# A gated conformer/gMLP layer on 8 cores: x loaded by one queue, the mixing bias spread by a matmul, and parts of the middle moved by a tile or more

## The chip, the cores and the metric

The kernel runs on the 8 cores of one Trainium2 chip. The metric is the device time in microseconds (us) of the slowest core, as a median of several executions; lower is better. Every core computes 128 of the 1024 prompt positions and one of the 8 sample sequences of 4 tokens. The cores exchange nothing.

## The reference

```python
h = _rmsnorm(x, g_mix)
z = h @ w_in + b_in            # [GLU 2*1024 | u, v 2*1536 | gates 2*1024]
glu = a_lin * sigmoid(a_gate)
ya = depthwise_causal_conv(concat(conv_prev, glu), conv_w, conv_b)     # width 31
ya = silu(layernorm(ya)) @ w_a_out
new_conv = conv_in[:, -30:]                                            # an output
u, v = split(gelu(zb));  v = layernorm(v)                              # v is an output
mixed = einsum('gts,bnsgc->bntgc', tril(w_s), v) + b_s                 # 8 groups, 128x128
yb = (u * mixed) @ w_b_out
m = sigmoid(g_a) * ya + sigmoid(g_b) * yb
x = x + m @ w_o
x = x + square(relu(rmsnorm(x) @ w_ff1)) @ w_ff2                       # 1024 -> 4096 -> 1024
x = x + sigmoid(rmsnorm(x) @ w_ple_gate + b) * (p @ w_ple)
y = rmsnorm(x)
```

All data are float32.

## The kernel before, in words

Activations lie feature-major: a tile is 128 features by 132 positions (162 in stage A, which also needs the 30 positions ahead). Each output tile j is a chain of matmuls over the tiles of its input (the depth). The stages run in the order A (16 tiles, the GLU), V (12, j = 16 to 27), U (12, j = 28 to 39), GATES (16, j = 40 to 55), B, AO, PE, O, F1, F2, G. SyncE (SP) streams 79 chunks of 1 MB of weights (chunk c, 16 blocks of 128x128) through a ring of 8 slots.

Some chunks are *native*: TensorE reads float32 from the ring (line 506). The others are *split*: ScalarE (ACT) writes a rounded high part (`w_hi`, line 705), VectorE (DVE) writes the float16 rest (`w_lo`, `low_half`, line 1076), and TensorE multiplies both (lines 531 and 539). Chunks 3 to 7 (tiles 6 to 15), 24 and 25 (tiles 48 to 51) and most of the later stages are split.

No scheduler works here: every engine's program is written out by hand, with semaphores. The order of the small work between the tiles is set by tables. `AUX_AT` says ahead of which tile TensorE does each small product: the mean and the variance of v (`v_mean`, `v_var`), the turning of v to token-major (`turn0` to `turn2`), the four products with the mixing matrices (`mix0` to `mix3`), the mean and the variance of the convolution (`c_mean`, `c_var`). These use two PSUM banks in turn, so one of them waits until the one two places ahead in the list `AUX` has been read. `TURN_AT` and `C_SQUARE_AT` say after which tile ScalarE copies the turned v out and squares the centred convolution.

VectorE does most of the depthwise convolution in single taps (`taps_of`, line 1068), as filler between what others wait for; GpSimd (POOL) and ScalarE do three of the eight tiles. The sum over the finished convolution (`sum_tiles(conv, ...)`, line 1014 for `total`) feeds `c_mean`; the taps must all be done for it. Ahead of the first real matmul TensorE does `WARM_UP` = 20 matmuls of 128 columns. The mixing bias `b_s` is loaded by a DMA that repeats the same 4 KB for all 128 partitions (`bs_p`).

## Time and profile before

| | |
|---|---|
| median of the runs | 291.63 us |
| the profiled execution | 291.53 us |
| its span, slowest core (core 3) | 289.8 us |
| spans of the eight cores | 288.3 to 289.8 us |
| granted TensorE clock, mean by core | 0.993 to 0.998 |

The span runs from the first to the last instruction of one core; the execution's own time is 1.7 us longer. Times in the rows are counted from the start of the span. A matmul in float32 appears as two records, so "x16" is eight matmuls.

### The profile page before, as it was taken

The page shows a single profiled execution, that of the slowest core. Times are in us where ns is not written, and L with a number is a line of the kernel's source. Part 1 is how long each engine was busy: PE and PEld are TensorE (multiplying, and loading weights), DVE is VectorE, ACT ScalarE, POOL GpSimd, SP SyncE. Part 2 cuts the span into 40 slices and gives each one's busy share as a digit, 9 for nine tenths or more (in the row PEclk, how much of TensorE's full clock was granted, in tenths as well). Part 3 has the DMA queues.
Part 4 walks back from the last instruction along what each step waited for, and adds up shares of the span by engine and source line. Part 5 has one row for each costly group of instructions (what it writes and reads, how often), then busy time and mean ns, then how long its engine had stood idle before and what let it go on. Part 6 is the DMA issues. An engine that isn't in the chain of part 4 may idle for free.

```text
span 289.8 us, 6698 instructions; the slowest of 8 cores (288.3 to 289.8 us)
## 1 busy us (share of the span) xinstructions
PE 278.7 (96%) x2634; PEld 271.8 (94%) x2634; DVE 253.9 (88%) x503; ACT 205.2 (71%) x413; POOL 95.0 (33%) x116
## 2 busy tenths in 40 slices
PE   8799999999899998999999999999999999999992
PEld 8798999999899998999999999999999999999991
DVE  1579999999999797989469989999999999994884
ACT  3446799997959725968057794867769688875383
POOL 1082355986690032001135460332625110120000
PEclk9999999999999999999999999999999999999999
DMA  6999999999999999999999999999999999997001
GB/s 163 314 331 326 344 338 325 325 254 353 318 331 347 304 341 343 339 297 335 326 344 325 292 337 338 327 334 310 343 337 330 330 339 329 347 345 294 0 2 75
DMA packets 13711, 87.16 MB, mean 301 GB/s; under 512 B 1648, under 2 KB 2416, under 8 KB 3824
## 3 DMA queue, kind: packets, MB, share of 16 engines
q1 hardware_dynamic: 12384, 84.51, 87.9%
q10 hardware_dynamic: 1296, 2.23, 2.9%
q8 instruction: 21, 0.34, 0.5%
q14 instruction: 10, 0.08, 0.1%
HBM read 85.13 MB, written 1.60 MB: 299 GB/s over the span
## 4 chain that ended last, share of the span: by engine, by line
PE 47%; DVE 34%; issue 6%; ACT 6%; POOL 3%; DMA 3%; DVEq 0%; POOLq 0%; ACTq 0%
PE acc L506 19%; PE acc L531 17%; DVE w_lo L1076 16%; PE acc L539 9%; DVE acc L1068 3%; DMA x<-x_in 3%; DVE halves L1273 3%; DVE relu L1278 2%; ACT vn L797 2%; DVE f L1153 1%; DVE vsq L1001 1%; DVE sq L1001 1%; ACT w_hi L705 1%; PE aux L586 1%; POOL h_hl L940 1%
## 5 line engine op out<-in xcount | busy, mean ns | idle before, releaser
L1076 DVE SCALAR_TENSOR_TENSOR w_lo<-weights_ring,w_hi 128x1024 f16<-128x1024 f32 x94 | 116.5, 1277 | 3.0 <-ACT w_hi L705 3.0
L705 ACT ACTIVATE w_hi<-weights_ring 128x1024 fp32r<-128x1024 f32 x94 | 93.6, 1045 | 10.0 <-PE acc L539 6.1
L506 PE MATMUL acc<-h,weights_ring 128*128 128x132 f32 (+1 forms) x608 | 71.1, 276 | 0.0
L506 PEld LDWEIGHTS acc<-h,weights_ring 128*128 128x128 f32 x608 | 70.0, 189 | 0.0
L1068 DVE SCALAR_TENSOR_TENSOR acc<-glu,pt,acc 128x128 f32<-128x128 f32 x145 | 38.3, 342 | 0.0
L531 PE MATMUL acc<-f_hl,w_hi 128*128 128x264 f32 x256 | 35.4, 290 | 0.2 <-DVE f L1153 0.2
L531 PE MATMUL acc<-xg_hl,w_hi 128*128 128x264 f32 x224 | 33.9, 293 | 0.1
L531 PEld LDWEIGHTS acc<-f_hl,w_hi 128*128 128x128 f32 x256 | 32.2, 189 | 0.4 <-POOL f_hl L963 0.4
L963 POOL TENSOR_TENSOR f_hl<-f,f_hl 128x264 fp32r<-128x264 f32 x16 | 19.1, 1195 | 34.1 <-ACT f L866 34.1
L531 PEld LDWEIGHTS acc<-xg_hl,w_hi 128*128 128x128 f32 x224 | 28.8, 189 | 0.3 <-DVE relu L1278 0.3
L736 ACT ACTIVATE prod<-glu,pt 128x128 f32<-128x128 f32 x90 | 28.8, 396 | 0.0
L963 POOL TENSOR_TENSOR xg_hl<-gate_b,xg_hl 128x132 fp32r<-128x132 f32 x16 | 9.9, 616 | 42.3 <-ACT xg_hl L873 39.5
L919 POOL TENSOR_TENSOR prod<-prod 128x1024 f32<-128x1024 f32 (+1 forms) x9 | 20.9, 2326 | 8.2 <-DVE total L1014 4.8
L531 PE MATMUL acc<-h_hl,w_hi 128*128 128x324 f32 (+1 forms) x112 | 19.1, 313 | 0.1
L506 PE MATMUL acc<-gate_b,weights_ring 128*128 128x132 f32 x160 | 19.1, 278 | 0.0
L506 PEld LDWEIGHTS acc<-gate_b,weights_ring 128*128 128x128 f32 x160 | 18.4, 190 | 0.0
L539 PE MATMUL acc<-xg,w_lo 128*128 128x132 f16 x224 | 18.0, 222 | 0.0
L539 PE MATMUL acc<-f,w_lo 128*128 128x132 f16 x256 | 17.9, 221 | 0.0
L865 ACT ACTIVATE f_hl<-relu 128x264 fp32r<-128x264 f32 x16 | 6.7, 418 | 13.5 <-DVE relu L1278 13.5
L531 PEld LDWEIGHTS acc<-h_hl,w_hi 128*128 128x128 f32 x112 | 16.0, 189 | 0.3 <-issue 0.3
L539 PEld LDWEIGHTS acc<-f,w_lo 128*128 128x128 f16 x256 | 15.0, 97 | 0.8
L506 PE MATMUL acc<-conv,weights_ring 128*128 128x132 f32 x128 | 14.6, 276 | 0.0
(153 smaller groups left out, 430.5 us busy)
## 6 DMA issues: line engine op xcount, KB each, us to landing
weights_ring<-weights_in SPq DMA_DIRECT2D x77, 1024.0 KB, 15.1
weights_ring<-first_tiles_in SPq DMA_DIRECT2D x4, 512.0 KB, 9.9
v_out<-v_kept SPq DMA_DIRECT2D x1, 792.0 KB, 18.6
wm<-ws_t_in ACTq DMA_DIRECT2D x1, 512.0 KB, 10.6
bs_p<-bs_p_in ACTq DMA_DIRECT2D x1, 512.0 KB, 19.5
x<-x_in SPq DMA_DIRECT2D x1, 324.0 KB, 4.2
x<-x_in ACTq DMA_DIRECT2D x1, 324.0 KB, 8.0
y_out<-m SPq DMA_DIRECT2D x1, 264.0 KB, 2.1
```

The lines of the kernel that those rows point to most:

```text
L506: last = pe.matmul(bank(j, n), w, operand(k), start=k == 0, stop=k == depth - 1)
L531: pe.matmul(bank(j, 2 * n), w_hi[slot_of(q)][:, at * P:(at + 1) * P], hl(k), start=k == 0, stop=False)
L539: return pe.matmul(bank(j, n), w_lo[slot_of(q)][:, at * P:(at + 1) * P], low(k), start=False, stop=stop)
L705: act.activation(high, raw, ACT.Copy, scale=UP).then_inc(w_hi_done, 1)
L736: made = act.activation(dst, src, ACT.Copy, scale=w)
L797: act.activation(vn[:, k, :], vt[:, k, :], ACT.Identity, scale=col(LNV_G, k), bias=col(LNV_B, k)).then_inc(vn_done, 1)
L865: act.activation(f_hl[:, 2 * p:2 * p + 2, 0, :], two_rows(relu, p), ACT.Square)
L919: pool.tensor_tensor(sums[:, 0:count, :], sums[:, 0:count, :], row[:, 0:count, :], ALU.add).then_inc(side_added, 1)
L963: pool.tensor_tensor(hl[:, :, 1, :], rows, hl[:, :, 0, :].bitcast(F32), ALU.subtract).then_inc(done, 1)
L1068: dve.scalar_tensor_tensor(out=dst, in0=src, scalar=w, in1=row, op0=ALU.mult, op1=ALU.add).then_inc(conv_step, 1)
L1076: dve.scalar_tensor_tensor(out=lower, in0=raw, scalar=UP, in1=high.bitcast(F32), op0=ALU.mult, op1=ALU.subtract).then_inc(w_lo_done, 1)
L1273: dve.tensor_reduce(source, banks.rearrange("p b (s t) -> p b t s", s=2), AX_X, ALU.add).then_inc(summed, 1)
```

## The change

1. SP loads both halves of x, one behind the other; ACT's queue loads the bias instead, as one row of 4 KB.
2. After 16 of its 20 warm-up matmuls TensorE multiplies a column of 1/1024 with that row (two matmuls of 512 columns over one partition), and ScalarE copies the result, times 1024, to `gb`, where the mixing adds it. The repeated load of 512 KB is gone.
3. The load of the taps stands behind chunk 3 of the weights and not behind chunk 2, that of the convolution's state behind chunk 5.
4. VectorE starts the first taps behind the first `w_lo`; 12 taps that stood ahead of the sums over v, and 12 that stood ahead of its root, are done later.
5. `v_var` stands ahead of tile 36 and not 35; the turns and `mix0` and `mix2` stand one tile sooner; `c_mean` is ahead of tile 44 and not 49, `c_var` ahead of 51 and not 53. VectorE's centring and its second sum over the convolution's tiles stand between the mixes.
6. The last rows of the GLU (`window`) are copied aside by GpSimd and stored behind v, at the end of the weights.

```diff
-WARM_UP = 20
+WARM_UP, BS_AT = 20, 16
+TAPS_BEHIND, STATE_BEHIND = 3, 5
-    ["norm1", "v_mean", "v_var", "turn0", "turn1", "turn2", "mix0", "mix1", "mix2", "mix3",
-     "c_mean", "c_var", "norm2", "norm3", "norm4"])}
+    ["norm1", "v_mean", "v_var", "turn0", "turn1", "turn2", "mix0", "c_mean", "mix1", "mix2", "mix3",
+     "c_var", "norm2", "norm3", "norm4"])}
-AUX_AT = {"v_mean": 31, "v_var": 35, "turn0": 42, "turn1": 42, "turn2": 43,
-          "mix0": 44, "mix1": 45, "mix2": 47, "mix3": 48, "c_mean": 49, "c_var": 53,
+AUX_AT = {"v_mean": 31, "v_var": 36, "turn0": 41, "turn1": 41, "turn2": 42,
+          "mix0": 43, "c_mean": 44, "mix1": 45, "mix2": 46, "mix3": 48, "c_var": 51,
...
+            sp.wait_ge(window_moved, 2)
+            sp.dma_start(io["window"], window_kept).then_inc(glu_stored, 16)
...
-            for _ in range(WARM_UP):
+            for n in range(WARM_UP):
+                if n == BS_AT:
+                    pe.wait_ge(bs_row_loaded, 16)
+                    for half in range(2):
+                        last = pe.matmul(acc[:, EARLY_BANKS + half, :], ones_d[0:1, :], bs_row[:, half * 512:(half + 1) * 512], start=True, stop=True)
+                    last.then_inc(bs_spread, 1)
...
+            act.wait_ge(bs_spread, 1)
+            for n in range(2):
+                act.activation(gb[:, 2 * n:KB:3, 0:CHUNK], bs_rows[:, n:GROUPS:2, :], ACT.Copy, scale=float(D)).then_inc(bs_placed, 1)
+            for n, rows in enumerate((slice(0, P // 2), slice(P // 2, P))):
+                act.activation(gb[rows, 1:KB:3, 0:CHUNK], bs_rows[rows, n:GROUPS:2, :], ACT.Copy, scale=float(D)).then_inc(bs_placed, 1)
...
-            act.wait_ge(glu_stored, 16)
+            act.wait_ge(window_moved, 1)
...
+            pool.wait_ge(window_copied, 2)
+            pool.wait_ge(tile_done, GATE_TILES[-1] + 1)
+            pool.tensor_copy(window_aside, window_rows).then_inc(window_moved, 1)
...
+            pool.wait_ge(m_done, KD)
+            pool.wait_ge(window_moved, 1)
+            pool.tensor_copy(window_kept, window_aside).then_inc(window_moved, 1)
...
-            taps_of((0, 1), TAPS - 13)
-            taps_of((3, 4, 5), 14)
+            taps_of((0, 1), TAPS - 8)
+            taps_of((3, 4, 5), 10)
             dve.wait_ge(v_done, KB)
...
-            taps_of((3, 4, 5), 7)
+            taps_of((3, 4, 5), 3)
             inverse("v_var")
...
-            taps_of((3, 4, 5), TAPS - 26)
+            taps_of((3, 4, 5), TAPS - 18)
...
+            dve.wait_ge(window_moved, 2)
             for p in range(KF // 2):
...
             dve.wait_ge(v_stored, 16)
+            dve.wait_ge(glu_stored, 16)
...
-V_SQUARE_AT, V_ROOT_AT, VN_AT, TURN_AT = 31, 34, 37, 41
-GB_HIGH_AT, C_SQUARE_AT = 45, 49
+V_SQUARE_AT, V_ROOT_AT, VN_AT, TURN_AT = 31, 34, 37, 40
+GB_HIGH_AT, C_SQUARE_AT = 45, 44
```

VectorE at the start of stage A's split tiles, before (`h` at the head is the float16 copy of h, `glu<-xa` places the convolution's state, the rows that write `acc` from `glu` are taps, `w_lo` is `low_half`, `a_rows` the sum of a split tile's two products):

```order
L1044 TENSOR_SCALAR h_79<-h 128x1296
L1050 COPY glu<-xa 128x8x30
L1064 TENSOR_SCALAR acc<-glu,pt 128x128 x2
L1068 SCALAR_TENSOR_TENSOR acc<-glu,pt,acc 128x128 x4
L1076 SCALAR_TENSOR_TENSOR w_lo_97<-weights_ring,w_hi_98 128x1024 x2
L1068 SCALAR_TENSOR_TENSOR acc<-glu,pt,acc 128x128 x8
L1076 SCALAR_TENSOR_TENSOR w_lo_99<-weights_ring,w_hi_100 128x1024
```

The same place after:

```order
L1068 TENSOR_SCALAR h_79<-h 128x1296
L1095 SCALAR_TENSOR_TENSOR w_lo_96<-weights_ring,w_hi_97 128x1024 x2
L1083 TENSOR_SCALAR acc<-glu,pt 128x128 x2
L1087 SCALAR_TENSOR_TENSOR acc<-glu,pt,acc 128x128 x2
L1095 SCALAR_TENSOR_TENSOR w_lo_98<-weights_ring,w_hi_99 128x1024
```

The state's placing and six taps no longer stand ahead of the first `w_lo`, and four taps and not eight stand between the second and the third.

TensorE from the tiles of U to the mixes, before (the L506 rows are eight matmuls for each tile; L577 turns v, L586 mixes, L564 are the means):

```order
L564 MATMUL aux<-total,ones_b 128x132
L506 MATMUL acc<-h,weights_ring 128x132 x56
L577 MATMUL aux<-ident,vn 128x128 x8
L506 MATMUL acc<-h,weights_ring 128x132 x8
L577 MATMUL aux<-ident,vn 128x128 x4
L506 MATMUL acc<-h,weights_ring 128x132 x8
L586 MATMUL aux<-wm,v_tok 128x128
L586 MATMUL aux<-wm,v_tok 128x256
L586 MATMUL aux<-wm,v_tok 128x128
L506 MATMUL acc<-h,weights_ring 128x132 x8
L586 MATMUL aux<-wm,v_tok 128x128
```

The same place after:

```order
L576 MATMUL aux<-total,ones_b 128x132
L518 MATMUL acc<-h,weights_ring 128x132 x40
L589 MATMUL aux<-ident,vn 128x128 x8
L518 MATMUL acc<-h,weights_ring 128x132 x8
L589 MATMUL aux<-ident,vn 128x128 x4
L518 MATMUL acc<-h,weights_ring 128x132 x8
L598 MATMUL aux<-wm,v_tok 128x128
L598 MATMUL aux<-wm,v_tok 128x256
L598 MATMUL aux<-wm,v_tok 128x128
L518 MATMUL acc<-h,weights_ring 128x132 x8
L576 MATMUL aux<-total,ones_d 128x132
L518 MATMUL acc<-h,weights_ring 128x132 x8
```

The turns stand five tiles behind `v_var` and not seven, and `c_mean` (ones_d) stands one tile behind the first mix, ahead of the other three.

## Rows read from the trace of the kernel before

**Rows 1.** The page: busy time of each engine, and the DMA engines in 40 slices

```profile
PE 278.7 (96%) x2634; PEld 271.8 (94%) x2634; DVE 253.9 (88%) x503; ACT 205.2 (71%) x413; POOL 95.0 (33%) x116
...
DMA  6999999999999999999999999999999999997001
```

**Rows 2.** Busy time by stretch: PE, PEld, DVE, ACT, POOL, PEclk, DMA share, GB/s

```profile
1.00:5.00 4.00, 3.76 (x17) 3.76 (x18) 0.00 (x0) 1.49 (x2) 0.62 (x4) 1.00 0.75 168
5.00:7.00 2.00, 2.00 (x20) 2.00 (x19) 0.90 (x2) 1.39 (x4) 0.00 (x0) 1.00 0.74 212
...
45.00:70.00 25.00, 25.00 (x225) 25.00 (x224) 24.55 (x91) 23.70 (x79) 19.20 (x19) 1.00 1.00 310
...
170.00:225.00 55.00, 54.89 (x557) 53.57 (x556) 54.26 (x81) 41.47 (x69) 20.93 (x22) 1.00 1.00 331
```

**Rows 3.** TensorE's timeline: start, length, instruction, idle time ahead and its releaser

```profile
1.24 6.59 PE L593 MATMUL aux<-ones_b,ones_d 128*128 128x128 f32 x40 [1.24 <-POOL ones_b L905]
8.77 2.49 PE L506 MATMUL acc<-xg,weights_ring 128*128 128x162 f32 x16 [0.94 <-DMA weights_ring<-first_tiles_in]
11.99 0.54 PE L564 MATMUL aux<-total,ones_d 128*128 128x162 f32 x2 [0.73 <-DVE total L1014]
...
23.63 1.42 PE L531 MATMUL acc<-h_hl,w_hi 128*128 128x324 f32 x8
...
29.14 0.75 PE L539 MATMUL acc<-h,w_lo 128*128 128x162 f16 x8 [0.48 <-DVE w_lo L1076]
...
77.80 0.49 PE L564 MATMUL aux<-total,ones_b 128*128 128x132 f32 x2 [0.80 <-DVE total L1014]
...
115.92 0.49 PE L564 MATMUL aux<-total,ones_d 128*128 128x132 f32 x2 [0.96 <-DVE total L1014]
```

**Rows 4.** Who waited for whom: us in total, times, longest

```profile
PEld aux L577 <- ACT v_tok L801: 0.3, 1, 0.3
```

**Rows 5.** The chain of waits around the mixes: start, length, piece

```profile
96.15 0.88 PE aux L586 x6
97.03 1.80 PE acc L506 x16
```

**Rows 6.** The issue of chunk 3, and its time from issue to landing

```profile
L457 SPq DMA_DIRECT2D weights_ring<-weights_in x1: 640/640/640, 5.0 to 5.0; - x1
...
DMA to landing us min/median/max: 17.4/17.4/17.4
```

**Rows 7.** ACT's high part of chunk 3, on its timeline

```profile
22.43 2.01 ACT L705 ACTIVATE w_hi<-weights_ring 128x1024 fp32r<-128x1024 f32 x2 [2.48 <-DMA weights_ring<-weights_in]
```

**Rows 8.** DVE's timeline: stage A, the taps and root of v, the convolution's sum

```profile
20.25 0.90 DVE L1050 COPY glu<-xa 128x240 f32<-128x240 f32 x1
...
23.52 2.36 DVE L1076 SCALAR_TENSOR_TENSOR w_lo<-weights_ring,w_hi 128x1024 f16<-128x1024 f32 x2
...
65.28 0.98 DVE L1001 TENSOR_TENSOR vsq<-vt 128x792 f32<-128x792 f32 x1 [0.34 <-ACT vt L772]
...
77.66 5.51 DVE L1068 SCALAR_TENSOR_TENSOR acc<-glu,pt,acc 128x128 f32<-128x128 f32 x21
...
84.09 1.81 DVE L1124 TENSOR_TENSOR vt<-vt,rstd 128x1584 f32<-128x1584 f32 x1
...
93.83 0.30 DVE L1014 TENSOR_TENSOR total<-sq 128x132 f32<-128x132 f32 x1
```

**Rows 9.** The page: DMA issues, KB each, us from issue to landing

```profile
v_out<-v_kept SPq DMA_DIRECT2D x1, 792.0 KB, 18.6
...
bs_p<-bs_p_in ACTq DMA_DIRECT2D x1, 512.0 KB, 19.5
x<-x_in SPq DMA_DIRECT2D x1, 324.0 KB, 4.2
x<-x_in ACTq DMA_DIRECT2D x1, 324.0 KB, 8.0
```

**Rows 10.** DVE's timeline: the first gate of stage G

```profile
274.85 0.30 DVE L1317 TENSOR_TENSOR xa<-acc,rstd 128x132 f32<-128x132 f32 x1
```

More of the change, by code:

```diff
@@ L303, in build @@
         window_rows = pe_out.rearrange("p k t -> p (k t)")[:, 0:2 * KD * HIST].rearrange("p (s k t) -> p s k t", s=2, k=KD)
+        window_cols = 2 * KD * HIST
+        window_aside = relu.rearrange("p k t -> p (k t)")[:, 0:window_cols].rearrange("p (s k t) -> p s k t", s=2, k=KD)
+        window_kept = gated[:, KB - KD:, :].rearrange("p k t -> p (k t)")[:, 0:window_cols].rearrange("p (s k t) -> p s k t", s=2, k=KD)
         a = conv
@@ L445, in _ @@
             load_x(sp, 0)
+            load_x(sp, 1)
             for piece in range(2 * PIECEWISE):
@@ L457, in _ @@
                 sp.dma_start(weights[:, c % SLOTS, :], io["weights"][c - PIECEWISE]).then_inc(w_loaded[c % SLOTS], 16)
-                if c == PIECEWISE:
+                if c == TAPS_BEHIND:
                     sp.dma_start(taps[:, :, :], io["taps"]).then_inc(taps_loaded, 16)
+                if c == STATE_BEHIND:
                     sp.dma_start(state_rows, io["state"]).then_inc(hist_loaded, 16)
@@ L708, in _ @@
             act.dma_start(cols[:, :], io["cols"]).then_inc(cols_loaded, 16)
-            load_x(act, 1)
+            act.dma_start(bs_row, io["bs_p"]).then_inc(bs_row_loaded, 16)
             act.wait_ge(const_set, 1)
@@ L782, in _ @@
                     side_products(5)
-                if i == KB - 1:
-                    act.wait_ge(window_copied, 2)
-                    act.dma_start(io["window"], window_rows).then_inc(glu_stored, 16)
             def beside(j):
@@ L1097, in taps_of @@
                         convolve(k, 1)
-            dve.wait_ge(taps_loaded, 16)
-            taps_of((0, 1), 3)
             low_half(0, 0)
             low_half(0, 1)
-            taps_of((0, 1), 4)
+            dve.wait_ge(taps_loaded, 16)
+            dve.wait_ge(bs_placed, 4)
+            taps_of((0, 1), 2)
             for q in range(1, N_EARLY):
@@ L1107, in _ @@
                     early_sum(EARLY_TILES[2 * q - 2 + part])
+                if q == 1:
+                    dve.wait_ge(hist_loaded, 16)
+                    dve.tensor_copy(glu[:, :, SAMP:SAMP + HIST], state_rows.rearrange("p (k t) -> p k t", k=KD)).then_inc(hist_placed, 1)
             taps_of((0, 1), 3)
@@ L1147, in _ @@
             dve.wait_ge(samp_step, 2)
-            dve.wait_ge(bs_loaded, 32)
+            dve.wait_ge(bs_loaded, 16)
             dve.tensor_tensor(gb[:, :, CHUNK:], mixed_s[:, :, :], bs_s[:, :, :], ALU.add).then_inc(mixed, 1)
@@ L1163, in _ @@
             for q in range(4):
-                if q % 2 == 0:
-                    for part in range(2):
-                        low_half(N_EARLY + q // 2, part)
+                if q == 1:
+                    wait_aux(dve, "c_mean")
+                    mean = aux_bank("c_mean")
+                    dve.tensor_tensor(xa[:, :, :], conv[:, :, :], over_tiles(mean[:, 0:N], KD), ALU.subtract).then_inc(c_centred, 1)
+                if q == 2:
+                    dve.wait_ge(c_squared, 1)
+                    sum_tiles(sq, N, KD, sq)
+                if q:
+                    for part in range(2) if q < 3 else ():
+                        low_half(N_EARLY + q - 1, part)
                 name = f"mix{q}"
@@ L1170, in _ @@
                 parts = ps.rearrange("p (c t) -> p c t", t=CHUNK)
-                dve.tensor_tensor(gb[:, 3 * q:3 * q + 3:2, 0:CHUNK], parts[:, 0:4:3, :], bs_p[:, 2 * q:2 * q + 2, :], ALU.add).then_inc(mixed, 1)
+                dve.tensor_tensor(gb[:, 3 * q:3 * q + 3:2, 0:CHUNK], parts[:, 0:4:3, :], gb[:, 3 * q:3 * q + 3:2, 0:CHUNK], ALU.add).then_inc(mixed, 1)
                 for g, rows in enumerate((slice(0, P // 2), slice(P // 2, P))):
-                    dve.tensor_tensor(gb[rows, 3 * q + 1, 0:CHUNK], parts[rows, 1 + g, :], bs_p[rows, 2 * q + g, :], ALU.add).then_inc(mixed, 1)
+                    dve.tensor_tensor(gb[rows, 3 * q + 1, 0:CHUNK], parts[rows, 1 + g, :], gb[rows, 3 * q + 1, 0:CHUNK], ALU.add).then_inc(mixed, 1)
                 dve.wait_ge(mixed, 1 + 3 * (q + 1))
@@ L1181, in _ @@
             gate_sum(GATE_TILES[0])
-            wait_aux(dve, "c_mean")
-            mean = aux_bank("c_mean")
-            dve.tensor_tensor(xa[:, :, :], conv[:, :, :], over_tiles(mean[:, 0:N], KD), ALU.subtract).then_inc(c_centred, 1)
             gate_sum(GATE_TILES[1])
-            dve.wait_ge(c_squared, 1)
-            sum_tiles(sq, N, KD, sq)
             gate_sum(GATE_TILES[2])
```

14 lines of the change are left out of this document (6 added, 8 removed).

## The prediction

> **What bounds the kernel now.** I read the page first: TensorE is busy 96% of the span, VectorE 88%, and the 16 DMA engines are full from the second slice to the last weights [rows 1]. So three resources are nearly full, and only idle time of TensorE can be won ahead of the feed-forward stage. In F1 (170 to 225 us) VectorE is busy 54.26 of 55 us [rows 2]; that stretch keeps its length and is only shifted by what happens ahead of it. Next, TensorE's timeline: its waits ahead of stage B. They are 0.94 us for the first weights and 0.73 us for the sum over x, then 0.48 us for a `w_lo`, 0.80 us for `v_var`, 0.96 us for `c_var` [rows 3], and 0.3 us for the copied v [rows 4]. Together that is 4.2 us, the most that this change could win if it cleared all of them and made none. Outside these stages it touches nothing that TensorE waits for.
>
> **Part 1, the head.** Before, the first tile starts at 8.77 and its follower, the mean for norm1, at 11.99 [rows 3]. With x in one queue both halves come sooner than the 8.0 us that the second took on ACT's queue [rows 9], so the 0.73 us should go. But TensorE now has two more matmuls ahead of the first tile. A mix, 512 columns in all, takes 0.88 us [rows 5], so two matmuls of 512 columns cost 1.76 us if they cost the same over one partition. The warm-up shows 17 records up to 5.0 us and 20 from 5 to 7 [rows 2], so the 32nd ends at about 6.7; the spread ends at 8.45, and four more warm-ups (8 records of some 0.11 us) at 9.35. The first tile takes 8 matmuls of 0.28 us, so norm1 starts at about 11.6: **0.4 us gained**. Its bounds: nothing, if the bias row lands 0.4 us behind 6.7 and TensorE waits for it (a loss, if later still); at the other end a spread over one partition that costs next to nothing, which puts norm1 at 9.9 and leaves chunk 3, next, as the limit: 0.9 us. I take 0.4, as the only row with such widths is that of the mix. The Trainium skill, page "TensorE: Matmul & The Clock Gate", section "Why this matters for your kernels", says that a matmul with few rows to contract takes the same time as one with 128; by it the 1.76 us stand, by a cost in proportion to the rows they would be gone and the head would be limited by chunk 3 alone. No row here has such a matmul.
>
> **Part 2, chunk 3.** The split tiles start at 23.63 [rows 3], and the high part of chunk 3 started at 22.43, the moment the chunk landed (5.0 + 17.4) [rows 6, 7]. Taps and state, 248 KB, leave the queue ahead of it; at 330 GB/s that is 0.75 us. So `w_hi` allows a start at 22.75, and TensorE, 0.4 us sooner, comes at 23.2: covered, no wait. Behind it VectorE's `w_lo` for the third split tile no longer stands behind eight taps but four, so it comes over 1 us sooner and the **0.48 us** goes. What took its place is the placing of the state (0.90 us [rows 8]) two tiles on; the slack there was some 0.7 us and is raised by the taps that left, so I charge nothing. Gained at the end of stage A: 0.9 us.
>
> **Part 3, v.** The sums over v start when ScalarE has finished v (VectorE waited 0.34 us there [rows 8]); 12 taps fewer stand ahead of it, 3.1 us at the 0.26 us of part 4, which pays for the placing and the six taps that used to fill the wait for chunk 3 (20.25 to 23.52 [rows 8]). So the sums start 0.9 us sooner with the rest. `v_var` moves a tile (1.80 us [rows 5]) later on TensorE, which more than covers its wait: **0.80 us** gained. The 12 taps less ahead of the root let v be scaled about 4 us sooner than 85.9 (84.09 + 1.81 [rows 8]), so turns a tile sooner find their operands; ScalarE's copies follow after tile 40, and the 0.3 us shrinks to some 0.1: **0.2 us**. Gained up to the first mix: 1.9 us.
>
> **Part 4, c_mean: a new wait.** Now `c_mean` stands ahead of tile 44, where TensorE was at 97.03 [rows 5] and now comes at 95.1. It needs the total over the finished convolution. Before, that was there at 94.13 [rows 8], long before the old place of `c_mean`. From the wait for v on, VectorE has 63 taps to do where it had 51; 21 of them took 5.43 us (77.66 to 83.09, 0.26 us each) [rows 8], so 12 more are 3.1 us. The total comes at 94.1 - 0.9 + 3.1 = 96.3. TensorE waits **1.2 us**; bounds 0 (if VectorE's taps, with less beside them, run faster) and 3 (if VectorE has fallen behind in stage A too). Behind the waiting `c_mean` stand tile 44 and the other three mixes; `mix1` must also wait until VectorE has read `mix0`, which it can only do about 2 us after the total, just when tile 44 ends: no charge, but no slack either.
>
> **Part 5, the end of GATES.** Centring, squaring and the second sum now lie between the mixes, so the variance's total is ready several us ahead of tile 51, and the **0.96 us** for `c_var` [rows 3] goes. VectorE reaches the split tiles' sums at about 112, when TensorE needs the first of these banks again; it is close, bounds 0 and 0.5 us.
>
> **Part 6, what is off the path.** The 512 KB of repeated bias landed 19.5 us after issue [rows 9] in a stretch with 310 GB/s [rows 2]: without it, and with the window's 240 KB put behind the weights, the stream of weights is about 2.3 us ahead from there on. Nothing waited for it at that time, so this gains nothing itself; it only keeps the stream ahead of a TensorE that comes sooner. If it did not, the gain would be lost to landings. v is issued behind the last weights and lands 18.6 us later [rows 9], now with the window behind it (under 1 us more); the first gate of G, which now waits for both, is at 274.85 [rows 10], more than 5 us later. GpSimd's two copies stand where it waits for others. The Trainium skill, page "DMA: Bandwidth & Descriptors", section "Issuing engines are not separate DMA queues", says that the queues share the same engines and interleave; by it one queue for x wins order, not bandwidth. The rows 4.2 and 8.0 us for equal halves [rows 9] fit that, as the second half shared its time with weights.
>
> **The sum.** 0.4 + 0.5 + 0.8 + 0.2 - 1.2 + 0.95 = 1.65 us. The profiled execution took 291.53 us, 0.1 below the median of 291.63, so I predict **289.9 us**.
>
> **Rivals.** (a) *The new wait does not come.* VectorE is done with the taps when `c_mean` stands ready, and the head wins up to what chunk 3 allows (0.9 us): 291.55 - 1.65 - 1.2 - 0.5 = 288.2 us. For it: GpSimd and ScalarE load the same stretch less once their products are done. Against it: VectorE has no idle time in this stretch that could take in 3.1 us. (b) *It does next to nothing.* The spread and its row cost what the head wins, and the stall at `c_mean` is 2 us: 291.3 us. (c) *Slower.* One mechanism: VectorE as the bound of the mixes. If the total of the convolution comes later than 96.3 + 1.65 = 98.0 us, the kernel is slower than before, since all three later mixes and the high and low parts of gb queue behind it. With VectorE 2.5 us later than I reckon it gives 291.5 + 0.85 = 292.4 us. For it: six taps and the placing left a stretch in which VectorE was waiting anyway and are now paid in a full one. (d) *The gain is taken back behind it*: F1 is bound by VectorE, and if VectorE's own backlog, not TensorE's arrival, set its start, the time stays 291.5. Against it: the first low parts of F1 wait for the square sum over x1, behind the last tile of O.
>
> **How the numbers follow.** The forecast (gain 0.8 to 2.4 us) gets 0.50; (a) 0.20; (b) and (d) together 0.16; (c) 0.14. The range of 288.0 to 292.0 us takes in nearly all of (a), (b) and (d) and half of (c). About 2% (5.8 us) is what a measurement of this kernel can tell from no change. No case reaches it below; faster by 2% would need more than all of TensorE's waits ahead of B: 0.02. Slower by 2% would need 6 us of new waits: 0.03. Within: 0.95.
>
> **What would show it.** In the changed profile: the spread as two matmuls of some 0.9 us starting near 6.7, the first tile near 9.4 without a wait, norm1 at 11.6; no wait for `w_lo` near 28 and none at `v_var`; a wait of about 1.2 us for the total ahead of `c_mean`, starting near 95; none at `c_var`; stage B's first matmul 1.6 us sooner than before; F1 as long as before. The forecast is wrong if `c_mean` waits over 2.8 us or not at all, if a mix waits for VectorE's reading of the one before, or if the weights land late.

## The result and the profile after

The changed kernel took 295.9 us (295.6 to 296.1, four runs) where the kernel before took 291.6: a ratio of 1.0159, 95% interval 1.0133 to 1.0184. It is 4.4 us slower, outside the range of the prediction and on the other side of no change. In many of the later runs one or both halves of the chip (four cores each) ran at a lower clock; such cores are left out, and where a kernel has few or no runs free of them, the spans of its other cores stand for it ("cores at full clock"; a half is four cores that are all at full clock). By that measure the kernel before has a median of 288.7 us and the changed one 293.3.

The 32 spans of the changed kernel's four runs fall into two groups, 15 of 291.0 to 291.7 us and 17 of 293.2 to 294.4. So there are two costs, one that some cores pay and one that all do.

**The head.** TensorE's timeline on core 7, the slowest (start, length, instruction, in brackets the idle time ahead of it and its releaser):

```profile
1.24 6.55 PE L610 MATMUL aux<-ones_b,ones_d 128*128 128x128 f32 x32 [1.24 <-POOL ones_b L923]
7.72 1.98 PE L608 MATMUL acc<-prod,ones_d 1*128 1x512 f32 x4
9.63 1.43 PE L610 MATMUL aux<-ones_b,ones_d 128*128 128x128 f32 x8
10.85 3.81 PE L518 MATMUL acc<-xg,weights_ring 128*128 128x162 f32 x16
14.50 0.44 PE L576 MATMUL aux<-total,ones_d 128*128 128x162 f32 x2
```

The same on core 2:

```profile
7.13 1.98 PE L608 MATMUL acc<-prod,ones_d 1*128 1x512 f32 x4
9.04 1.16 PE L610 MATMUL aux<-ones_b,ones_d 128*128 128x128 f32 x8
10.03 2.37 PE L518 MATMUL acc<-xg,weights_ring 128*128 128x162 f32 x16
12.24 0.44 PE L576 MATMUL aux<-total,ones_d 128*128 128x162 f32 x2
```

The spread takes 1.98 us on both, and nothing waits. But the first tile takes 3.81 us on core 7 and 2.37 on core 2. The view by stretch (PE, PEld, DVE, ACT, POOL, then the granted clock) has the cause, on core 7:

```profile
7.00:9.00 2.00, 2.00 (x10) 1.26 (x10) 1.90 (x5) 0.99 (x4) 0.00 (x0) 1.00 1.07 309
9.00:11.00 2.00, 2.00 (x11) 1.38 (x10) 0.26 (x1) 1.27 (x3) 0.00 (x0) 0.84 0.97 268
11.00:13.00 2.00, 2.00 (x9) 2.00 (x8) 0.00 (x0) 0.88 (x2) 0.00 (x0) 0.50 1.07 336
13.00:15.00 2.00, 2.00 (x13) 2.00 (x13) 0.00 (x0) 0.03 (x1) 0.00 (x0) 0.80 0.96 307
```

and on core 2:

```profile
11.00:13.00 2.00, 2.00 (x17) 2.00 (x16) 0.00 (x0) 0.60 (x2) 0.00 (x0) 1.00 1.03 338
```

A busy TensorE at half clock: 2.00 us busy in both, but 9 records on core 7 and 17 on core 2. Behind the one-partition matmuls the granted clock fell to 0.50, which is 1.2 GHz of 2.4, on six of the eight cores (norm1 at 14.06 to 14.73 there); on cores 2 and 6 it stayed at 1.00 (12.24 and 11.82; the same cores had 12.15 and 11.76 before, core 3 11.99 [rows 3]). Norm1 stands 6.77 to 6.78 us behind the start of the spread where the clock fell (14.50 - 7.72), 5.11 and 5.12 where it did not (12.24 - 7.13): the clock costs 1.66 us, and the rest of the way to 2.4 is the later end of the warm-up on these cores. VectorE had the total over x long before (at 9.26 us on core 7) and waited.

**The middle**, on every core. TensorE on core 7, from `v_var` on:

```profile
80.10 0.39 PE L576 MATMUL aux<-total,ones_b 128*128 128x132 f32 x2
89.33 1.03 PE L589 MATMUL aux<-ident,vn 128*128 128x128 f32 x8
93.44 0.66 PE L589 MATMUL aux<-ident,vn 128*128 128x128 f32 x4 [1.27 <-ACT v_tok L819]
95.73 1.04 PE L598 MATMUL aux<-wm,v_tok 128*128 128x128 f32 x6
100.37 0.49 PE L576 MATMUL aux<-total,ones_d 128*128 128x132 f32 x2 [1.80 <-DVE total L1038]
...
115.02 0.44 PE L576 MATMUL aux<-total,ones_d 128*128 128x132 f32 x2
...
118.31 1.96 PE L518 MATMUL acc<-h,weights_ring 128*128 128x132 f32 x15 [1.37 <-DVE a_rows L1101]
```

The waits at `v_var` and `c_var` [rows 3] are gone, and three came: 1.27 us for the copied v ahead of `turn2` (0.3 before [rows 4]), 1.80 at `c_mean`, and 1.37 ahead of tile 52 for the sum that frees its bank. VectorE there:

```profile
66.08 0.98 DVE L1025 TENSOR_TENSOR vsq<-vt 128x792 f32<-128x792 f32 x1 [1.07 <-ACT vt L794]
...
71.30 1.80 DVE L1140 TENSOR_TENSOR vt<-vt,aux 128x1584 f32<-128x1584 f32 x1 [0.64 <-PE aux L576]
...
82.46 3.44 DVE L1146 TENSOR_TENSOR vt<-vt,rstd 128x1584 f32<-128x1584 f32 x1
...
100.03 0.29 DVE L1038 TENSOR_TENSOR total<-sq 128x132 f32<-128x132 f32 x1
...
117.82 1.11 DVE L1101 TENSOR_REDUCE a_rows<-acc 128x132 f32<-128x264 f32 x3
```

and GpSimd beside the scaling of v:

```profile
82.14 2.09 POOL L937 TENSOR_TENSOR prod<-prod 128x896 f32<-128x896 f32 x1 [0.49 <-ACT prod L758]
84.31 2.72 POOL L940 TENSOR_TENSOR prod<-prod 128x512 f32<-128x512 f32 x1
```

The scaling takes 3.44 us where it took 1.81 [rows 8], and the second of these GpSimd sums takes 2.72 (1.27 before). The times fit two engines that take turns: the scaling starts 0.32 us into GpSimd's first sum (82.46) and ends 1.67 us behind that sum's end (85.90 and 84.23); GpSimd's second sum starts inside the scaling and ends 1.13 us behind it (87.03). VectorE is idle for 1.07 and 0.64 us ahead of v, where the taps left, and full behind it. From the square sum over x1 on, everything is only later: from there to the square sum of G core 2 took 97.1 us, and 96.9 before.

### The profile page after: what moved, and what is told of

Its sections match the earlier page's. It is cut to its first block, busy times and chain, and to the rows that moved or that the text cites. A ratio compares the mean times of both kernels' runs of the same rounds, so it can differ in the third digit from the quotient of the medians.

```text
span 294.4 us, 6714 instructions; the slowest of 8 cores (291.3 to 294.4 us)
## 1 busy us (share of the span) xinstructions
PE 282.3 (96%) x2638; PEld 274.8 (93%) x2638; DVE 255.9 (87%) x503; ACT 207.5 (71%) x417; POOL 97.8 (33%) x118
## 3 DMA queue, kind: packets, MB, share of 16 engines
q10 hardware_dynamic: 866, 1.13, 1.3%
## 4 chain that ended last, share of the span: by engine, by line
PE 51%; DVE 38%; issue 6%; ACT 3%; POOL 1%; DVEq 0%; POOLq 0%
PE acc L518 20%; PE acc L543 18%; DVE w_lo L1095 16%; PE acc L551 9%; DVE acc L1087 4%; PE aux L610 3%; DVE halves L1298 3%; DVE relu L1303 2%; DVE sq L1025 2%; DVE vsq L1025 1%; DVE f L1175 1%; ACT w_hi L722 1%; DVE vt L1146 1%; DVE rstd L1043 1%; DVE gb L1205 1%
## 5 line engine op out<-in xcount | busy, mean ns | idle before, releaser
L981 POOL TENSOR_TENSOR f_hl<-f,f_hl 128x264 fp32r<-128x264 f32 x16 | 17.5, 1096 | 36.0 <-ACT f L884 36.0
L981 POOL TENSOR_TENSOR xg_hl<-gate_b,xg_hl 128x132 fp32r<-128x132 f32 x16 | 10.9, 678 | 41.4 <-ACT xg_hl L891 38.6
```

What stands on the lines that cost most here:

```text
L981: pool.tensor_tensor(hl[:, :, 1, :], rows, hl[:, :, 0, :].bitcast(F32), ALU.subtract).then_inc(done, 1)
```

## The experiments

Twelve different kernels, five of them measured more than once. `no_spread` and those built on it load the bias by the repeating DMA again, so that the middle can be seen without the head's fall of the clock. The diffs are excerpts.

### head_alone: the head on the kernel before

```diff
             load_x(sp, 0)
+            load_x(sp, 1)
...
-            load_x(act, 1)
+            act.dma_start(bs_row, io["bs_p"]).then_inc(bs_row_loaded, 16)
...
+                if n == BS_AT:
+                    pe.wait_ge(bs_row_loaded, 16)
...
```

> The kernel before with the head of the change alone (both halves of x on SP's queue, the bias row spread by two matmuls over one partition, the copies into gb); everything behind stage A's first tiles is as before. Theory 1: matmuls over one partition let the granted clock fall. Then on most cores the granted clock falls to about 0.5 within 9 to 13 us, tile 0 takes 3.4 to 4.0 us and not 2.4, norm1 starts near 14.5 and not 12.0, and the time is about 2.4 us longer than before: 294.0 us. Rival, the forecast: the clock stays at 1.00, norm1 starts at 11.6 and the time is 0.4 us shorter than before. Second rival: the clock falls, but the loss is absorbed by later waits (w_lo, v_var, c_var), and the time is within 0.5 us of before.

Ratio 1.0058 (1.0034 to 1.0082): 1.7 us slower. In the profiled run the clock fell on two cores (spans 290.6 and 291.5 us) and stayed on six (287.7 to 288.8, at the level of before). The cost is that of theory 1 where the clock falls, and nearly nothing is gained where it does not. No later wait took the loss in: F1's square sum is at 175.6 and 175.8 us on the two and at 172.9 to 173.8 on the six.

### spread_k128, spread_k128b, spread_rows2: the same spread over 128 partitions

```diff
-pe.matmul(acc[:, EARLY_BANKS + half, :], ones_d[0:1, :], bs_row[:, half * 512:(half + 1) * 512], start=True, stop=True)
+pe.matmul(acc[:, EARLY_BANKS + half, :], ones_d[:, :], bs_all[:, half * 512:(half + 1) * 512], start=True, stop=True)
...
```

> The changed kernel with one edit: the two spreading matmuls contract over all 128 partitions (the bias row over rows that are zeroed beforehand), with the same columns and the same place, so that their time stays as it was (1.98 us for both). Theory 1 (one row of multiplications is too little for the clock): the granted clock stays at 1.00 through tile 0 on all cores, tile 0 takes 2.4 us, norm1 starts at 12.0 to 12.3, and the time is 2.0 to 2.4 us less than the changed kernel's, about 293.6 us. Rival (the fall has another cause: the change of operands, the write to another bank, or the order of warm-up and spread): the clock falls as in the changed kernel, and the time stays at 295.9.

This one was confounded: its row was issued behind the zeroing of the tile and landed late, and TensorE waited up to 3.24 us for it (1.0188, 1.0141 to 1.0234). Even so the clock stayed at 1.00 on seven cores; it fell on core 1, where TensorE had been idle for 2.44 us ahead of the spread, and not on cores 0 and 5 with 3.24 and 3.21 us. The second form loads the row without that delay, into 32 partitions, and zeroes the other 96:

> The spread over all 128 partitions once more, now without delaying the bias row: the row is loaded into 32 partitions (128 KB) and the other 96 are zeroed beside it, and both matmuls contract over 128 partitions. Theory 1: on cores where the spread begins at 7.3 us or later without a wait ahead of it, the granted clock stays at 1.00 (with one partition it fell there ten times out of ten), tile 0 takes 2.4 us, and the time is 2.0 to 2.4 us less than the changed kernel's: 293.6 us (more if the row lands late: add the wait). Rival: with a start at 7.3 us or later the clock falls as with one partition, and the time stays at 295.9.

> The same kernel as spread_k128b, on an undisturbed chip. In its first trace the granted clock stayed at 1.00 in the head on all eight cores, with the spread beginning between 6.61 and 7.55 us; what it is worth could not be timed. Theory 1: clock at 1.00 on all cores again, tile 0 2.4 us, norm1 at 11.6 to 12.4, and a time 2.3 us less than the changed kernel's: 293.6 us. Rival: the slowest core was never one on which the clock fell, and the time stays at 295.9.

spread_k128b and spread_rows2 are the same kernel; of the former only the head is used. spread_rows2 took 294.2 and 294.6 us, 1.5 us less than the changed kernel (ratio to before 1.0119, 1.0091 to 1.0148). TensorE on core 6 of spread_rows2, where the spread begins latest of all:

```profile
8.09 1.96 PE L611 MATMUL acc<-prod,ones_d 128*128 128x512 f32 x4
9.88 1.05 PE L613 MATMUL aux<-ones_b,ones_d 128*128 128x128 f32 x8
10.77 2.37 PE L520 MATMUL acc<-xg,weights_ring 128*128 128x162 f32 x16
12.98 0.44 PE L578 MATMUL aux<-total,ones_d 128*128 128x162 f32 x2
```

```profile
11.00:13.00 2.00, 2.00 (x17) 2.00 (x16) 0.00 (x0) 1.23 (x3) 0.00 (x0) 1.00 0.89 279
```

The matmuls take as long (1.88 to 1.98 us), the clock stays at 1.00. In three traces with this form (the third is mid_k128, below), 24 cores, none fell, 11 of them with a start of 7.42 us or later (six without a wait for the row ahead of it); with one partition every core with such a start fell. Theory 1 holds. The gain is 1.5 and not 2.3 us as the row of 32 partitions comes later: norm1 stands at 12.98 us on that core, 1.75 us ahead of the latest of the changed kernel (14.73) and not 2.3.

### spread_early: the one-partition spread sooner

```diff
-WARM_UP, BS_AT = 20, 16
+WARM_UP, BS_AT = 20, 10
```

> The changed kernel with the spread behind 10 of the 20 warm-up matmuls and not behind 16, so that it starts about 1 us sooner on every core. In 24 traces of single cores with the spread so far (changed kernel, head_alone, c_late) the granted clock fell on all ten where it began at 7.29 us or later and on none of the fourteen where it began by 7.13. Theory 1a (what counts is whether the one-partition matmuls come soon enough that enough full matmuls follow or lead): with a start of 5.5 to 6.9 us no core falls, tile 0 takes 2.4 us on all cores, norm1 starts at 11.8 to 12.2, and the time is 2.3 us less than the changed kernel's: 293.6 us. Rival: the fall only moves to a sooner time, on as many cores, and the time stays at 295.9. If the bias row lands later than the spread's place, TensorE waits for it, and the start shows it.

My theory 1a fell. Only the head of this run is used. The granted clock fell on cores 0, 2, 5 and 7, now from the stretch of 7 to 9 us on (on core 2 from 9). On cores 1, 3 and 6 it reads 1.00 throughout, but there the spread itself ran at half pace, and so did the ten warm-ups behind it. Core 1, TensorE and the view by stretch:

```profile
5.80 3.78 PE L608 MATMUL acc<-prod,ones_d 1*128 1x512 f32 x4
16.18 0.44 PE L576 MATMUL aux<-total,ones_d 128*128 128x162 f32 x2
```

```profile
11.00:13.00 2.00, 2.00 (x11) 2.00 (x11) 0.00 (x0) 0.77 (x2) 0.00 (x0) 1.00 1.04 348
```

The first tile starts at 13.8 to 13.9 us and norm1 at 16.0 to 16.2 on these three, later than on any core of the changed kernel. TensorE begins the kernel before at this half pace too (17 records up to 5 us, then 20 in 2 us [rows 2]), and the column of the granted clock does not show it; the records per stretch do. Only core 4 stayed clear of both (norm1 at 12.50). No place is safe for such matmuls by its time alone; what I can say is what they are.

### no_spread: the change without the spread

```diff
-            act.dma_start(bs_row, io["bs_p"]).then_inc(bs_row_loaded, 16)
...
+                    act.dma_start(bs_p[:, :, :].rearrange("p g t -> p (g t)"), io["bs_p"].partition_broadcast(P)).then_inc(bs_loaded, 16)
```

> The changed kernel without the spread: the bias is loaded by the repeating DMA of 512 KB behind V's first tile, as before, and the 20 warm-up matmuls stand in a row. x stays on SP's queue, and the middle stays as changed. Theory 1: clock at 1.00, norm1 near 11.3 (x lands sooner, and nothing stands between the warm-up and tile 0), the time 2.4 to 3.2 us less than the changed kernel's: 292.7 to 293.5 us. Theory 2 (the middle costs 2.5 us by itself) says that it stays above the kernel before, at 291.6, by 1 to 2 us. Rival: the middle gains as forecast (1.2 us), and the time falls below that of before, to about 290.5.

293.1 us in its one run with all cores at full clock; cores at full clock 291.1 (24 spans), against 293.3 for the changed kernel and 288.7 for before. No core's clock falls, norm1 stands at 11.0 to 11.9 us: one queue for x is worth 0.1 to 1.0 us against the 11.99 of before, 0.7 us between the medians of the eight cores (11.32 and 12.03). The sum over v is multiplied at 67.4 to 68.3 us where before it was at 69.4 to 69.6, but F1's square sum at 175.2 to 176.2 where it was at 173.4 to 174.7. By the medians of the eight cores stage A gives 1.7 us and the middle loses 3.7. On core 3 its three waits are 1.41, 1.80 and 1.37 us, less the 0.80 at `v_var` that went: 3.8 us.

### c_late: c_mean and c_var in their old places

```diff
-          "mix0": 43, "c_mean": 44, "mix1": 45, "mix2": 46, "mix3": 48, "c_var": 51,
+          "mix0": 43, "mix1": 45, "mix2": 46, "mix3": 48, "c_mean": 49, "c_var": 53,
...
```

> The changed kernel with c_mean back ahead of tile 49, c_var back ahead of 53, and VectorE's centring and second sum back between the sums of the split gate tiles; the head, the taps, v_var, the turns and the mixes stay as changed. Theory 2: the waits of 1.8 us at c_mean and 1.37 us ahead of tile 52 go, about 1 us comes back at c_var, and the time is 2.0 to 2.5 us less than the changed kernel's: 293.4 to 293.9 us. Rival (VectorE's backlog is the bound, wherever its work stands): the waits only move to the mixes and to the gates' sums, and the time falls by less than 0.5 us.

The rival was right: 0.4 us less. 295.3 to 295.6 us (1.0136, 1.0108 to 1.0163); on cores whose clock did not fall 290.8 to 291.4 us against 291.0 to 291.7. The waits moved, core 3:

```profile
90.83 0.66 PE L589 MATMUL aux<-ident,vn 128*128 128x128 f32 x4 [1.27 <-ACT v_tok L819]
...
101.79 1.14 PE L598 MATMUL aux<-wm,v_tok 128*128 128x128 f32 x6 [1.35 <-DVE gb L1195]
...
117.00 0.49 PE L576 MATMUL aux<-total,ones_d 128*128 128x132 f32 x2 [1.11 <-DVE total L1038]
```

VectorE was late with the convolution's total whatever stood behind it, so `mix2` waited for its reading of `mix0`, and `c_var` for the second sum.

### pool_behind: GpSimd's last sums behind the scaling of v

```diff
                         pool.wait_ge(total_done, SUMS_BEHIND[n, group])
+                    if (n, group) == (2, 3):
+                        pool.wait_ge(v_scaled, 1)
```

> The kernel no_spread with one more edit: GpSimd's last group of sums (896, 512, 256 and 128 columns) waits until VectorE has scaled v, so that VectorE's multiplication of v (128x1584) has no GpSimd addition beside it. Theory 2a (the two engines get in each other's way there: 3.37 us where it took 1.81 before, and the 512-column sum 2.72 where it took 1.28): the multiplication takes 1.8 us, v_tok is there 1.5 us sooner and the wait of 1.4 us ahead of turn2 is gone; the total of the convolution is 1.5 us sooner too, so that c_mean's wait stays at 1.8; the time is 1.4 us less than no_spread's: 291.7 us. Rival: the multiplication is slow for another reason and stays at 3.4 us, or the contention moves to taps; then the time stays at 293.1.

> The same kernel as pool_behind, on an undisturbed chip: its first run was on a chip on which every kernel took 27 us more, and showed only that the multiplication of v takes 1.81 us when GpSimd stands aside. Theory 2a: no wait ahead of turn2, 1.8 us at c_mean as in no_spread, 1.4 us less than no_spread's 293.1: 291.7 us. Rival: c_mean's wait takes over the 1.4 us, since TensorE comes sooner and the total does not; then the time stays at 293.1.

> The kernel pool_behind once more, as the base of the other two in the same call. 291.6 us as measured in one run; the waits are 1.66 us at c_mean and 1.33 us ahead of tile 52, and none at turn2. If theory 2a is wrong and 291.6 was chance, the time is that of no_spread, 293.1.

291.58 us in the one run with all cores at full clock; cores at full clock 289.4 in pool_behind2 and 289.5 in pool_behind3, against 291.1 for no_spread: 1.6 us less. pool_behind gives no time to compare. Core 3 of pool_behind2, VectorE, GpSimd and TensorE:

```profile
79.39 1.81 DVE L1137 TENSOR_TENSOR vt<-vt,rstd 128x1584 f32<-128x1584 f32 x1
```

```profile
83.45 1.27 POOL L930 TENSOR_TENSOR prod<-prod 128x512 f32<-128x512 f32 x1
```

```profile
88.94 0.60 PE L589 MATMUL aux<-ident,vn 128*128 128x128 f32 x4
91.19 1.04 PE L598 MATMUL aux<-wm,v_tok 128*128 128x128 f32 x6
95.68 0.49 PE L576 MATMUL aux<-total,ones_d 128*128 128x132 f32 x2 [1.66 <-DVE total L1030]
```

One wait on GpSimd, whose last sum still ends at 86.07 us, far ahead of VectorE's total (95.33), gives both engines their durations of before, and the wait at `turn2` is gone. Theory 2a holds.

### mid_before: the old middle behind the new head

```diff
-          "mix0": 43, "c_mean": 44, "mix1": 45, "mix2": 46, "mix3": 48, "c_var": 51,
+          "mix0": 44, "mix1": 45, "mix2": 47, "mix3": 48, "c_mean": 49, "c_var": 53,
...
-            taps_of((3, 4, 5), 10)
+            taps_of((3, 4, 5), 11)
...
-            taps_of((3, 4, 5), 3)
+            taps_of((3, 4, 5), 7)
             inverse("v_var")
```

> The kernel no_spread with the middle as in the kernel before: the turns, mix0, mix2, c_mean and c_var in their old places, VectorE's centring and second sum behind the mixes, and 20 of the 24 taps that were moved behind v back ahead of it. What stays of the change: x on one queue, taps and state behind chunks 3 and 5, the first w_lo ahead of the taps, v_var a tile later, the window stored last. Theory 2 (VectorE's work per stretch is what the middle costs, 24 taps and the centring moved into the stretch from 80 to 118 us): no wait at c_mean nor ahead of tile 52, turn2 waits about 1 us for v_tok, stage A's end is 1.2 us sooner than before and that reaches the end: 290.3 us, 1 us less than before. Rival: VectorE's stretch from 65 to 94 us is full in either order, the gain of stage A is lost there again, and the time equals that of before, 291.4.

> The same kernel as mid_before, on an undisturbed chip (its first run there was 27 us slow, as every kernel's, and TensorE waited for nothing in the middle). Theory 2: 290.3 us, 1 us less than before, with turn2 waiting about 1 us for v_tok and no wait at c_mean or ahead of tile 52. Rival: VectorE's stretch from 65 to 94 us is full in either order, and the time equals that of before, 291.4.

(15 of the 24 taps went back, not 20.) mid_before gives no time to compare; in mid_before2 cores at full clock: 289.0, against 288.7; 292.99 us in the one run with all at full clock, through one core with 291.3. The 1.2 us of stage A (`v_mean` at 68.14 on core 0 against 69.36) are there up to `mix0` (94.73 against 95.94) and are gone at `c_var`, which waits 1.12 us for VectorE and starts at 115.17 us (114.75 before). The rival was right: in the old order VectorE sets `c_var` and takes in what stage A wins.

### mid_k128: old middle, spread over 128 partitions, GpSimd behind v

> All of the change but its two costs: the spread over 128 partitions as in spread_rows2, the middle as in mid_before2, and GpSimd's last sums behind the scaling of v. If both theories hold and the costs add up, the time is that of mid_before2 (290.3 us) plus the time between the two heads (norm1 at 12.1 and not at 11.4: 0 to 0.7 us): 290.3 to 291.0 us, a little below before. Rival: what the head gains is taken back at v_tok either way, and the time is that of before, 291.4.

291.6 to 292.6 us (1.0044, 1.0028 to 1.0060), 0.5 us above the rival's guess. `c_var` waits 1.11 to 1.15 us as in mid_before2, so this middle still gives nothing of stage A's gain on; norm1 and all behind it are later with the spread (11.7 to 12.7 us, `c_var` at 115.6 in the median and not 115.1).

### sum_sooner: one sum ahead of mix3

```diff
+                if q == 3:
+                    gate_sum(GATE_TILES[0])
                 name = f"mix{q}"
...
-            gate_sum(GATE_TILES[0])
             gate_sum(GATE_TILES[1])
```

> The kernel pool_behind with one more edit: VectorE adds the two products of the first split gate tile (48) ahead of mix3's additions and not behind them. In pool_behind tile 48 was done at 107.3 us, but its sum stood behind mix3 and started at 113.1, and TensorE waited 1.33 us for its bank ahead of tile 52. Theory 2b (the wait ahead of tile 52 is made by the place of that sum alone): the wait is gone, stage B starts 1.3 us sooner, and the time is 290.3 us, where pool_behind's was 291.6. Rival: VectorE's low halves for stage B or gb's high part come no sooner, so that TensorE waits at B instead, and the time stays at 291.6.

> The kernel sum_sooner once more, for a ratio to the kernel before: its first call had disturbed times only, with spans of 287.5 to 288.0 us on the four undisturbed cores, 0.8 us below those of before. Theory 2b: 290.0 us, 0.9 us less than before (290.9). Rival: the undisturbed cores of the first call were chance, and the time is that of pool_behind, 291.6.

All 32 spans at full clock of sum_sooner: median 287.8, against 289.5 for pool_behind3 and 288.6 for before, measured together with it. sum_sooner2 gives no time to compare, so that there is no ratio over whole runs. VectorE and TensorE on core 0:

```profile
110.98 0.43 DVE L1093 TENSOR_REDUCE a_rows<-acc 128x132 f32<-128x264 f32 x1
```

```profile
95.62 0.49 PE L576 MATMUL aux<-total,ones_d 128*128 128x132 f32 x2 [1.79 <-DVE total L1030]
...
112.03 7.43 PE L518 MATMUL acc<-h,weights_ring 128*128 128x132 f32 x64
```

No wait ahead of tile 52: a sum of 0.43 us, whose tile had been ready for almost 6 us (107.5 and 113.1 us on core 3 of pool_behind2), had held TensorE up for 1.33.

### c_middle: c_mean one mix later

```diff
-          "mix0": 43, "c_mean": 44, "mix1": 45, "mix2": 46, "mix3": 48, "c_var": 51,
+          "mix0": 43, "mix1": 45, "c_mean": 46, "mix2": 47, "mix3": 48, "c_var": 52,
...
```

> The kernel pool_behind with c_mean one mix later: the order is mix0, mix1, c_mean (ahead of tile 46), mix2 (47), mix3 (48), c_var (52); VectorE does mix0 and mix1 first, then the low halves, the centring, the second sum, the sum of tile 48, and mix2 and mix3. Theory 2 (c_mean's wait of 1.66 us is there because it stands ahead of what VectorE can deliver, the wait ahead of tile 52 because the sum stands behind two mixes): both waits are gone or below 0.5 us, and the time is up to 3 us less than pool_behind's 291.6: 288.7 to 289.5 us, faster than before. Rival (VectorE's backlog is the bound in any order): the waits reappear at mix2, c_var or stage B, and the time is 291 us or more.

No gain: cores at full clock 289.65, against 289.5 for pool_behind3. The rival was right in that the waits only moved. No wait at `c_mean` or tile 52, but `mix3` waits until VectorE has read `c_mean`'s bank, 2.30 us on core 0:

```profile
98.11 0.39 PE L576 MATMUL aux<-total,ones_d 128*128 128x132 f32 x2
100.13 1.04 PE L598 MATMUL aux<-wm,v_tok 128*128 128x128 f32 x6
105.27 1.14 PE L598 MATMUL aux<-wm,v_tok 128*128 128x128 f32 x6 [2.30 <-DVE xa L1182]
```

On core 2 the wait was 2.50 us, and the clock fell behind it, TensorE and the view by stretch:

```profile
105.10 1.80 PE L598 MATMUL aux<-wm,v_tok 128*128 128x128 f32 x6 [2.50 <-DVE xa L1182]
```

```profile
105.00:110.00 5.00, 4.90 (x29) 4.61 (x30) 4.35 (x8) 1.34 (x2) 0.00 (x0) 0.66 1.02 364
```

`mix3` took 1.80 us and not 1.14. The 34 spans fall into two groups: 16 with a mean granted clock of 0.993 or more (median 288.65 us, 0.8 less than pool_behind3) and 18 with one of 0.991 or less (290.15). So one longer wait in place of two shorter ones wins where the clock stays; that the lower group paid with the clock is seen in core 2's trace alone.

### taps_fill: six taps back into VectorE's idle time

```diff
-            taps_of((3, 4, 5), 10)
+            taps_of((3, 4, 5), 11)
...
-            taps_of((3, 4, 5), 3)
+            taps_of((3, 4, 5), 4)
             wait_aux(dve, "v_mean")
...
-            taps_of((3, 4, 5), TAPS - 18)
+            taps_of((3, 4, 5), TAPS - 20)
```

> The kernel sum_sooner with six of the 24 moved taps put back: three ahead of the sums over v and three ahead of its centring, where VectorE had 0.84 and 0.43 us idle. Theory 2c (what c_mean waits for is VectorE's work, and idle time ahead of v was opened by moving the taps behind it): the six taps (1.57 us) cost 0.3 us there and leave the stretch ahead of the convolution's total, c_mean's wait of 1.66 us falls to about 0.4, and the time is 1.2 us less than sum_sooner's: 288.9 us. Rival: v comes later by as much as the taps take, and turn2's wait comes back, so that the time is the same as sum_sooner's or longer.

> The kernel taps_fill once more: its first call was on a chip on which every kernel took some 29 us more. Theory 2c: c_mean's wait of 1.66 us falls to about 0.4, no wait at turn2 or ahead of tile 52, and the time is 288.9 us, 2 us less than before (290.9). Rival: v comes later by as much as the taps take and turn2 waits again; then the time is 290 us or more.

taps_fill gives no time to compare. In taps_fill2 four spans were at full clock: 286.3 to 287.1, against 288.2 to 289.3 for the four of before: 2 us less, and 1.2 less than sum_sooner's 287.8. VectorE and TensorE on core 0:

```profile
62.99 0.98 DVE L1017 TENSOR_TENSOR vsq<-vt 128x792 f32<-128x792 f32 x1 [0.27 <-ACT vt L783]
...
68.26 1.79 DVE L1131 TENSOR_TENSOR vt<-vt,aux 128x1584 f32<-128x1584 f32 x1
...
93.76 0.30 DVE L1030 TENSOR_TENSOR total<-sq 128x132 f32<-128x132 f32 x1
```

```profile
88.92 0.60 PE L589 MATMUL aux<-ident,vn 128*128 128x128 f32 x4
91.16 1.04 PE L598 MATMUL aux<-wm,v_tok 128*128 128x128 f32 x6
94.11 0.49 PE L576 MATMUL aux<-total,ones_d 128*128 128x132 f32 x2
```

The idle 0.84 and 0.43 us are down to 0.27 and nothing, v is no later, and the total comes 1.6 us sooner than in pool_behind: no wait at `c_mean` (0.26 us on core 1).

### What the steps add up to

The kernels were measured at different times; before, measured beside them, had a median of 288.6 to 288.7 each time.

| kernel | each step | span, median of cores at full clock (number) |
|---|---|---|
| before | | 288.7 (25 halves of the chip) |
| changed | | 293.3 (8 halves) |
| no_spread | without the spread | 291.1 (6) |
| pool_behind | + GpSimd behind v's scaling | 289.5 (11) |
| sum_sooner | + one sum ahead of mix3 | 287.8 (8) |
| taps_fill | + six taps back | 286.6 (4 cores) |

The last beats both kernels by what could be seen of it, but as four spans and no ratio over whole runs; by sum_sooner's 32 spans the gain over before is 0.8 us.

## Why the prediction was wrong, step by step

**Part 1, the head: the step that failed most.** The spread's 1.76 us were nearly right (1.98). The two matmuls over one partition took 1.98 us and those over 128 took 1.88 to 1.98. The Trainium skill, "TensorE: Matmul & The Clock Gate", section "Why this matters for your kernels", has a matmul over 32 partitions take the same time as one over 128; the trace agrees, down to one partition. The step behind it failed, the four warm-ups that end at 9.35 and the first tile's "8 matmuls of 0.28 us": it took for granted that the clock stays. It fell, norm1 came at 14.06 to 14.73 on six cores and not at 11.6, and a gain of 0.4 us became a loss of 2.1 to 2.7, 1.66 of it the clock's. The warm-up, too, ended later than the 6.7 us I took from one core (7.1 to 8.0 on seven of eight), so that next to nothing was gained on the other two: TensorE can leave the half pace of its start later than in the row that I used (12 records from 5 to 7 us on core 7, 20 in that row). My bounds, 0 to 0.9 us, had no entry for the pace of what comes after.

**Part 2, chunk 3: right in kind, and worth more.** The wait for `w_lo` is gone, and the placing of the state took 0.28 us and not 0.90. `v_mean` stands 0.84 and 1.21 us sooner on cores 2 and 6 than before, near the 0.9 that I had with the head's 0.4. But the head had lost 0.1 us on both; stage A by itself gave 0.9 and 1.3, where I had 0.5.

**Part 3, v: the wait at `v_var` went as predicted (0.8 us); the second step failed.** I had v scaled 4 us sooner and a wait of 0.1 us for the copied v. It was scaled 2.3 us sooner (83.64 and not 85.95 us, both on core 2), and the wait was 1.27. I took 1.81 us for the scaling from the row of before, though the moved taps let it start inside a GpSimd sum and not just behind one; pool_behind2 gives the 1.6 us back.

**Part 4, `c_mean`: right in kind, mis-sized.** 1.2 us forecast, 1.80 measured. The total came at 98.1 us on core 2 and not at 96.3: 1.6 us from the slow scaling and 0.6 from idle time ahead of the centring, less 0.6 by which the sums over v started sooner than I had it. Ahead of those sums VectorE was idle for another 1.0 us that the moved taps could have filled. taps_fill shows the latter: with six taps back the wait is gone.

**Part 5: `c_var` right, the bank wrong.** `c_var` waits for nothing. But in the kernel before, seven of eight cores had `c_var` at 114.8 to 115.0 and only core 3, the one that I read, at 115.92 [rows 3]; the 0.96 us were one core's and not the kernel's. The bank ahead of tile 52 got 0 to 0.5 us and cost 1.37: VectorE reached the sums at 115.6 us on core 2 and not at 112, as its centring, its second sum (2.71 us) and the low halves stand ahead of them.

**Part 6: right.** F1 kept its length, and the window stored last delays nothing.

**The rivals.** (c) had the mechanism of the middle, VectorE as the bound of the mixes, and its point: slower if the total comes behind 98.0 us; it came at 98.1 us on core 2 and 100.3 on core 7. On core 6 it came at 97.7, and that core still ended 2.4 us later than before (291.3 and 288.9), so the point did not part the two cases. Its price of 0.85 us was for one wait, where three stood in line, and no rival had the clock. In the sum, 0.75 us gained in the middle became 3.7 lost, and 0.4 in the head became some 2.4 lost on the cores that end last; the better stage A gives 0.9 to 1.6 us of it back, 1.0 in the median (from norm1 to `v_mean` 56.4 us and not 57.4).

**Open.** What exactly lets the clock fall is not settled: with one partition it fell on 10 of 10 cores with a start of 7.29 us or later and on none of 14 with one up to 7.13, but in spread_early on 4 of 8 at 5.2 to 5.8, with three more that never left the half pace of the start until about 13.8. That the number of partitions decides at one and the same place is shown; where idle time alone is enough is not. Which instructions of VectorE and GpSimd slow down follows in these traces from which starts first: in the kernel before, the scaling started at 84.09 us on core 3, just behind GpSimd's sum of 512 columns (82.79 + 1.27 = 84.06), and kept its 1.81 us, and GpSimd's next sum (256 columns) started at 84.14 and took 2.34 us where it takes 0.72, ending 0.58 us behind the scaling. No run tried the order by itself.

## What to carry to other kernels

Cost a small matmul by what it does to the clock behind it, not only by its own length: contract over all partitions (with zeros) even when one would do. When filler work is moved off an engine's path, look for the idle time it leaves behind and for what the pieces behind it will now run beside; both were as large here as the wait that was to be removed. Read a wait, and the pace of the warm-up, on all cores before counting on it, and give work that only frees a bank the first place in which it is ready.

## What the hardware showed that I had not expected

- Behind 1.98 us of matmuls over one partition, ahead of which and behind which TensorE was never idle, the granted clock fell to 0.50 on six of eight cores, for about 3.4 us on core 7 (0.16, 0.50 and 0.20 of three stretches of 2 us missing, twice that at half clock); over 128 partitions, mostly zeros, it fell on none of 24, and in spread_k128 on one of 8, behind an idle 2.44 us.
- TensorE idle for 0.94 and 0.73 us in the head before [rows 3] left the clock at 1.00. Longer idle times went both ways: 2.30 us left it there on cores 0 and 1 of c_middle and 3.24 and 3.21 us on two of spread_k128, while 2.50 us (c_middle, core 2) and 2.44 us (spread_k128, core 1) were followed by a fall.
- With the spread sooner, TensorE kept the half pace of its start up to about 13.8 us on three cores, under a granted clock that reads 1.00.
- VectorE's 128x1584 product took 3.44 us and GpSimd's 128x512 sum 2.72 side by side, and 1.81 and 1.27 us apart. Each ended about its own length behind the end of the instruction of the other engine that it had started into (1.67 and 1.13 us).
